# A mixture-of-experts layer whose expert blocks finish output rows themselves

### Which function is being tuned?

```python
x = x + hier_moe(rmsnorm(x, norm2_g), ...)
y = rmsnorm(x, norm_f_g)

def hier_moe(x, ...):
    pg = softmax(x @ w_rg + b_rg)                  # 4 groups, the best one is taken
    pe = softmax(expert logits of that group)      # 4 experts, the best two are taken
    y = 0
    for e in range(16):
        hid = silu(x @ w_gate[e]) * (x @ w_up[e])  # 1024 -> 512
        y = y + gates[..., e:e + 1] * (hid @ w_down[e])   # 512 -> 1024
    return y
```

### Which lines change?

- The sums `z_d` are stored with four floats more behind each quarter row; the first of them counts how many experts have added to the token, and is zeroed at the start.
- Each block fetches its tokens' sums (`fetch_base`: 128 rows of full width, and up to 32 tokens more by quarters) into one buffer `Z`, adds gate times result straight from the accumulation banks (`sums`), writes rows whose count is 0 back (`keep_sums`), and norms all rows and stores those whose count is 1 to the output (`rows_out`, `store_rows`). Rows that don't belong get an index out of bounds. There is no accumulating DMA, and no pass over tiles behind the blocks.
- In the down product the block's first 128 tokens are the stationary operand and 512 output columns stream; tokens above 128 go to four groups of 32 rows of one bank, a quarter of the columns each.
- Block sizes change from 150, 150, six of 130, 135, 135, 140, 140 and four of 150 to 150, 150, five of 128, 136, 136, 140, 140, three of 150 and two of 128 at the end.
- Routing ranks the logits by comparing all pairs in a table (`routing`), in place of three rounds of first maximum; parts of the last two tiles' mixer and routing steps stand in another order, and `x` after the mixer is stored to `z_d` with one transfer in place of four.

```diff
 GpSimd, one turn of the loop
-            def turn(k, r, first=False):
-                load_ids(row_of(k + 3))
-                add_block(k, r, 7 * k + 2, first)
-                fetch_block(k + 3, 7 * k + 6)
+            def turn(j, n, longer, more=True):
+                if more:
+                    load_ids(row_of(j + 3))
+                keep_sums(j, n, longer)
+                if more:
+                    fetch_block(j + 3)
+                sums_kept(j, n, longer)
+                pool.wait_ge(out_ready, j)
+                fetch_base(j + 1)
+                store_rows(j, n)
...
+            def fetch_block(j):
+                pool.wait_ge(ids_in, 16 * j)
+                pool.wait_ge(xt_raw, NP + j - 2)
+                stand(4)
+                add_quarter()
+                pool.wait_ge(idt_ready, j)
+                stand(1)
+                gather_tokens([gathered] * NP)
...
+            def fetch_base(j):
+                pool.wait_ge(gi_ready, j)
+                stand(2)
+                g.indirect_dma_start(out=Z[:, 0:NQ, :].rearrange("p q d -> p (q d)"), out_offset=None, in_=z_d,
+                                     in_offset=bass.IndirectOffsetOnAxis(ap=gi[:, 0:1].bitcast(U32), axis=0)).then_inc(base_in, 16)
+                g.indirect_dma_start(out=Z[:, NQ, :], out_offset=None, in_=z_q,
+                                     in_offset=bass.IndirectOffsetOnAxis(ap=gi[:, 1:2].bitcast(U32), axis=0)).then_inc(base_in, 16)
...
 ScalarE, one block
+            def finish(j, n):
+                act.preload_act_table_set("natural_log_exp_and_others")
+                act.wait_ge(y_read, j + 1)
+                last = a.activation(scrap[:, 0:D].rearrange("p (q d) -> p q d", q=NQ), body, ACT.Square, accum_out=fs[:, 0, 0:1])
+                if n > P:
+                    for q in range(NQ):
+                        last = a.activation(scrap4[0:32, q * PIECE:(q + 1) * PIECE], Z[32 * q:32 * q + 32, NQ, 0:PIECE], ACT.Square,
+                                            accum_out=ss4[:, q:q + 1])
...
+                a.activation(fs[:, 2, 0:w], fs[:, 1, 0:w], ACT.Exp, scale=-0.5).then_inc(fs0, 1)
+                act.preload_act_table_set("silu_and_others")
+            def block_of(j, n, more=True):
+                silus(j, n)
+                if more:
+                    act.wait_ge(y_read, j + 1)
+                    load_tokens(row_of(j + 1))
+                finish(j, n)
...
 VectorE, one block
+            def finish(j, n, longer, more=True):
+                places_of(j, n)
+                sums(j, n)
+                rows_out(j, n, longer)
+                if more:
+                    units_of(j + 1)
+            def block_of(j, n, longer):
+                gather_turn(j)
+                products(j, n)
+                gather_scale(j)
+                finish(j, n, longer)
...
 TensorE, one block
+                gate_up(j, N)
+                pe.wait_ge(y_read, j)
...
+                    if N > P:
+                        for k in ks:
+                            for q in range(NQ):
+                                mm(B[YS][32 * q:32 * q + N - P, 0:PIECE], hid[:, k, P:N], wd[:, k, q * PIECE:(q + 1) * PIECE],
+                                   k == 0, k == KF - 1)
+                    for c, b in enumerate(YB):
+                        for k in ks:
+                            last = mm(B[b][:, :], hid[:, k, 0:P], wd[:, k, c * (D // 2):(c + 1) * (D // 2)], k == 0, k == KF - 1)
```

More of the change, by code:

```diff
@@ L57, in hymba_step @@
     CAP = MAXB * BLOCK
-    SLOTS = ((30, 1), (30, 1), (26, 6), (27, 2), (28, 2), (30, 2))
+    SLOTS = ((BLOCK, 1), (BLOCK, 1), (P, 5), (136, 2), (140, 2))
     NS = sum(n for _, n in SLOTS)
-    SIZES = [NP * r for r, n in SLOTS for _ in range(n)] + [BLOCK] * (NE - NS)
+    LR, FX = P, NE - 2
+    SIZES = [n for n, count in SLOTS for _ in range(count)] + [BLOCK] * (FX - NS) + [LR] * 2
+    SHORT = SIZES[:FX].count(P)
     NB = 2 * NE + 1
@@ L219, in hymba_step @@
         PICKB = ((2, 0, 3), (3, 3, 6), (0, 6, 8))
[L223 to L237, removed]
+        room = wout[:, 4:6, :].rearrange("p a b -> p (a b)")
+        Z = room[:, 0:(NQ + 1) * ZP].rearrange("p (q d) -> p q d", q=NQ + 1)
+        nfq = room[:, (NQ + 1) * ZP:(NQ + 1) * ZP + PIECE]
+        yo = room[:, (NQ + 1) * ZP + PIECE:(NQ + 1) * ZP + 2 * PIECE]
+        nfg, yt = wout[:, 6, :], wout[:, 7, :]
+        scrap = hT[:, :, :].rearrange("p k t -> p (k t)")
+        scrap4 = h2T[:, :, :].rearrange("p k t -> p (k t)")
+        few = mixT[:, :, :].rearrange("p k t -> p (k t)")
+        tok = few[:, 0:4].rearrange("p (a n) -> p a n", n=2)
+        ug, gi, u, gap, out_of_range, us, ub = (few[:, 4 + 2 * n:6 + 2 * n] for n in range(7))
+        gi = gi.bitcast(I32)
+        zi = few[:, 18:20].bitcast(I32)
+        osi = few[:, 20:24].bitcast(I32)
+        own = few[:, 24:28].bitcast(I32)
+        ss4 = few[0:32, 28:32]
+        seen = Z[:, 0:NQ + 1:NQ, PIECE]
+        body = Z[:, 0:NQ, 0:PIECE]
         B = [ctx.enter_context(nc.psum_tensor(f"bank{i}", [P, 512], F32)) for i in range(8)]
@@ L263, in hymba_step @@
         first = [sem(f"first{c}") for c in range(NP)]
[L264 to L270, removed]
+        tok_in, gi_ready, base_in, idx_ready = sem("tok_in"), sem("gi_ready"), sem("base_in"), sem("idx_ready")
+        took, y_read, z_main, z_over = sem("took"), sem("y_read"), sem("z_main"), sem("z_over")
+        squared, summed, fs0, out_ready = sem("squared"), sem("summed"), sem("fs0"), sem("out_ready")
+        out_main, out_over, seen_zeroed, nf_in = sem("out_main"), sem("out_over"), sem("seen_zeroed"), sem("nf_in")
+        row_step, logged = sem("row_step"), sem("logged")
         xp_ready, pick_ready, picked = sem("xp_ready"), sem("pick_ready"), sem("picked")
@@ L407, in _ @@
                 after(sp, "x1_ready", 2 * (t + 1))
[L408 to L411, removed]
+                sp.dma_start(z_d[START[t]:START[t] + R, :].rearrange("p (q d) -> p q d", q=NQ)[:, :, 0:PIECE],
+                             xbuf[0:R, t % 4, :].rearrange("p (q d) -> p q d", q=NQ)).then_inc(S["x1_stored"], 16)
                 after(sp, "xn2_ready", t + 1)
@@ L438, in _ @@
                 for half in range(2):
-                    sp.wait_ge(*((d0_used, j) if half == 0 else (dn_done, 3 * j)))
+                    sp.wait_ge(*((d0_used, j) if half == 0 else (dn_done, 2 * j)))
                     load_down(e, half)
[L443 to L448, removed]
             after(sp, "stores", 16 * 8)
@@ L591, in _ @@
                     scatter(i - 2)
+            side = [0]
             def stand(c):
+                c += side[0]
                 g.tensor_tensor(pad[:, c:c + 1], pad[:, 0:1], pad[:, 0:1], ALU.mult)
[L597 to L625, removed]
+            def fetch_block(j):
+                pool.wait_ge(ids_in, 16 * j)
                 pool.wait_ge(xt_raw, NP + j - 2)
@@ new lines, in indices_read, with keep_sums @@
+            def indices_read(j, longer):
+                pool.wait_ge(out_over, 32 * longer)
+                stand(7)
+                pool.wait_ge(out_main, 32 * (j - 1))
+                stand(8)
+            def keep_sums(j, n, longer):
+                pool.wait_ge(y_read, j + 1)
+                pool.wait_ge(idx_ready, j)
+                stand(6)
+                if longer is not None:
+                    indices_read(j, longer)
+                g.tensor_copy(own, osi).then_inc(took, 1)
+                stand(3)
+                g.indirect_dma_start(out=z_d, out_offset=bass.IndirectOffsetOnAxis(ap=zi[:, 0:1].bitcast(U32), axis=0),
+                                     in_=Z[:, 0:NQ, :].rearrange("p q d -> p (q d)"), in_offset=None,
+                                     bounds_check=TOK - 1, oob_is_err=False).then_inc(z_main, 16)
+                if n > P:
+                    g.indirect_dma_start(out=z_q, out_offset=bass.IndirectOffsetOnAxis(ap=zi[:, 1:2].bitcast(U32), axis=0),
+                                         in_=Z[:, NQ, :], in_offset=None,
+                                         bounds_check=NQ * TOK - 1, oob_is_err=False).then_inc(z_over, 16)
@@ new lines, in sums_kept, with store_rows @@
+            def sums_kept(j, n, longer):
+                pool.wait_ge(z_main, 16 * j)
+                if n > P:
+                    pool.wait_ge(z_over, 16 if longer is None else 16 * (longer + 1))
+            def store_rows(j, n):
+                pool.wait_ge(took, j)
+                stand(5)
+                for c, (dst, rows) in enumerate(((y_prompt[0], SEQ), (y_sample[0], DEC))):
+                    g.indirect_dma_start(out=dst, out_offset=bass.IndirectOffsetOnAxis(
+                        ap=own[:, 2 * c:2 * c + 1].bitcast(U32), axis=0), in_=yt, in_offset=None,
+                        bounds_check=rows - 1, oob_is_err=False).then_inc(out_main, 16)
+                    if n > P:
+                        g.indirect_dma_start(out=dst.rearrange("t (q d) -> (t q) d", q=NQ), out_offset=bass.IndirectOffsetOnAxis(
```

(180 more changed lines are left out.)

466 lines of the change are left out of this document (205 added, 261 removed).

### What did one profiled run look like?

The page is one execution under the profiler, slowest core; times in us unless marked ns, Lnnn a source line. Parts: engine busy times, 40 slices in busy tenths (PEclk is TensorE's granted clock), DMA queues, the critical chain, the costliest instruction groups (busy, mean ns, idle before and its releaser), DMA issues.

```text
span 939.7 us, 16689 instructions
## 1 busy us (share of the span) xinstructions
PE 880.8 (94%) x6339; PEld 755.1 (80%) x6339; DVE 431.1 (46%) x1166; ACT 154.5 (16%) x456; POOL 374.6 (40%) x576
## 2 busy tenths in 40 slices
PE   5989999999999999999989799999999999999960
PEld 3974987869588695886945699999999999999920
DVE  3144474645646456463557843333333333333264
ACT  2031212121311213111131210000000000000071
POOL 4040031210302103021150258767767776777524
PEclk9989999999999999999999899999999999999985
DMA  9930203030110301003027389999999999999883
GB/s 328 280 151 1 68 1 80 12 79 1 28 52 1 79 1 34 25 1 57 1 62 291 71 294 299 327 352 335 360 346 333 327 322 326 315 319 314 248 305 115
DMA packets 90039, 163.15 MB, mean 174 GB/s; under 512 B 48887, under 2 KB 59027, under 8 KB 81770
## 3 DMA queue, kind: packets, MB, share of 16 engines
q1 hardware_dynamic: 70062, 136.43, 41.5%
q0 software_dynamic: 17728, 25.28, 11.2%
q10 hardware_dynamic: 2188, 0.59, 0.3%
HBM read 139.83 MB, written 25.87 MB: 176 GB/s over the span
## 4 chain that ended last, share of the span: by engine, by line
PE 51%; DMA 16%; issue 11%; POOL 11%; DVE 9%; ACT 1%; POOLq 1%; DVEq 0%; SPq 0%; ACTq 0%
PE bank L1527 48%; DMA z_d<-wout,win 12%; POOL z_d L599 7%; DVE wout L1443 2%; POOL wout L551 2%; PE bank L1532 1%; DVE wout L1436 1%; DVE win L1482 1%; DMA wout<-h_d,idt 1%; DMA h2T<-z_d 1%; DVE win L1407 1%; PE bank L1732 0%; DMA xbuf<-in_x_prompt 0%; POOL pad L595 0%; PE bank L1645 0%
## 5 line engine op out<-in xcount | busy, mean ns | idle before, releaser
L1527 PE MATMUL bank<-wout,win 128*128 128x150 f32 (+3 forms) x2048 | 246.3, 282 | 1.1 <-DVE wout L1129 1.1
L1527 PEld LDWEIGHTS bank<-wout,win 128*128 128x128 f32 x2048 | 244.7, 190 | 1.2 <-DVE wout L1129 1.2
L1527 PE MATMUL bank<-hT,win 128*128 128x128 f32 (+1 forms) x1536 | 182.9, 279 | 0.0
L1527 PEld LDWEIGHTS bank<-hT,win 128*128 128x128 f32 x1536 | 178.6, 192 | 1.5 <-issue 1.2
L1527 PE MATMUL bank<-win 128*128 128x130 f32 (+5 forms) x1024 | 137.3, 294 | 2.7 <-DVE win L1428 1.4
L599 POOL DMA_INDIRECT z_d<-wout,win x75 | 125.2, 1669 | 27.1 <-issue 26.8
L1527 PEld LDWEIGHTS bank<-win 128*128 128x128 f32 (+2 forms) x1024 | 125.5, 191 | 12.3 <-issue 10.3
L1527 PE MATMUL bank<-win,hT 128*128 128x260 f32 (+3 forms) x512 | 122.2, 417 | 3.0 <-DVE xbuf L1247 1.5
L1527 PE MATMUL bank<-wout,mixT 128*128 128x512 f32 (+1 forms) x384 | 116.8, 487 | 1.8 <-ACT mixT L845 1.7
L1527 PEld LDWEIGHTS bank<-win,hT 128*128 128x128 f32 (+1 forms) x512 | 77.1, 173 | 43.0 <-issue 34.1
L1436 DVE STREAM_TRANSPOSE wout<-bank 128x480 f32<-128x480 f32 (+1 forms) x45 | 25.1, 603 | 156.7 <-DMA z_d<-wout,win 155.2
(11 more groups left out here) (308 smaller groups left out, 812.0 us busy)
## 6 DMA issues: line engine op xcount, KB each, us to landing
win<-in_w_gate SPq DMA_DIRECT2D x32, 1024.0 KB, 6.3
win<-in_w_up SPq DMA_DIRECT2D x32, 1024.0 KB, 9.2
win<-in_w_down SPq DMA_DIRECT2D x32, 1024.0 KB, 10.6
win<-in_w_in SPq DMA_DIRECT2D x4, 2048.0 KB, 20.1
xbuf<-in_x_prompt SPq DMA_DIRECT2D x8, 512.0 KB, 3.8
wout<-in_w_out SPq DMA_DIRECT2D x1, 4096.0 KB, 15.6
z_d<-xbuf SPq DMA_DIRECT2D x32, 128.0 KB
h_d<-xn SPq DMA_DIRECT2D x8, 512.0 KB, 2.7
```

The source lines that it names most:

```text
L1527: return nc.tensor.matmul(out, lhsT, rhs, start=first, stop=last)
```

### How fast was the old version?

| | before |
|---|---|
| median of 3 runs | 939.91 us |
| profiled execution: span | 939.7 us |
| PE busy | 880.8 us (94%) |
| DVE busy | 431.1 us (46%) |
| ACT busy | 154.5 us (16%) |
| POOL busy | 374.6 us (40%) |
| DMA moved | 163.15 MB, 90,039 packets, 48,887 of them under 512 B |

### What did the forecast say?

The prediction took a serial loop through the other engines, longer than TensorE's matmuls per block, to bound the kernel: 939.9 + 57 - 10 - 18 = 969 us. It predicted 967 us, range 932 to 996.

### What happened to the run time?

The kernel now needs 9.6% more time.

The kernel with the change takes 1029.98 us (median of 4 runs, 1027.22 to 1031.25) against 940.01 us before (median of 4): ratio 1.0956, 95% interval 1.0938 to 1.0973. It is 90 us slower. The profiled execution has a span of 1025.3 us.

What follows compares the result with a forecast made beforehand.

Steps and rivals of the forecast that it cites:

- +57: Expert loop: TensorE held 8 times 4.5 and 5 times 4.2 us by the serial loop, +57 us.
- -10: Last two blocks skip the token fetch; the start and matmuls give a little: -10 us together.
- -18: Ending: 31.6 us shrinks to about 14 us, as only one block's rows remain: -18 us.
- TensorE sets the pace before: Expert loop before: TensorE busy for all of 40 us shown; afterwards a series loop through other engines holds it.
- 24.5 us of matmuls: Expert loop: TensorE's own time for a 150-token block, in proportion to 21.3 us at 130 tokens.
- about 9 us: Loop, from sums added: square, root, scale, with ScalarE's id load and table switch, about 9 us.
- 10.2: Loop, after the rows: transpose 2.5 us, then fetching tokens 7.7 us.
- 7.9 had been put: Loop, fetching sums: one 1.3 us gather, then a second one that needs 6.6 us to land.
- Matmul time falls by 5 us: Down product: 8 times 512 streamed columns replace 32 times 128; 5 us less matmul time over 16 blocks.
- The way to the other side: Loop: long-row gathers land quickly, ScalarE takes 4 us, loop stays under matmuls: about 918 us; faster 0.22.

### Why was the prediction right in direction and too small?

The main cause of the 90 us is a loop of steps in series, once per block, that is longer than a block's matmuls. The sums of one block are added; its rows are squared and scaled; VectorE then transposes the next tokens; GpSimd gathers tokens for 7.9 us; only then does it fetch the next block's sums, into the one buffer that there is; and when those have landed the next additions may start. This took 30.9 us a block over the 13 blocks from the second to the fourteenth, where TensorE before needed 22.6 us a block with hardly a pause. What shows it: with the fetch of sums moved ahead of the token gathers on GpSimd, and nothing else changed, the kernel took 978.4 us in place of 1030.0. With 1.43 us of work that nobody uses put ahead of the fetch, 13 times, it took 20.0 us more. In 14 of the 16 blocks VectorE stood idle until the sums had landed, 141 us in all. Once the fetch was moved ahead, the landing of the write-back took the gathers' place in the loop: GpSimd waited for it (6.74 us in one block) before it might fetch. With the write-back left out as well the kernel took 953.6 us; left out in the change's own order, it saved only 5 us.

In the two profiled executions the difference comes apart into four pieces: the 13 blocks took 107.6 us more (401.8 against 294.2), the second block began 1.8 us sooner, the last two blocks, now of 128 tokens in place of 150, took 5.6 us less (49.4 against 55.0), and the time behind the last matmul 14.6 us less. Together that is +85.6 us, the difference of the two spans (the medians differ by 90). The forecast had +57 for the first, -10 for the start, the last two blocks and the matmuls, and -18 for the ending: the loop carries nearly all of the miss.

Point by point:

- *TensorE sets the pace before, and a loop through the other engines will set it after.* Right. TensorE waited 64.8 us for VectorE's products, which stand behind the rows, and no other engine was full.
- *The loop: 29 us for a block of over 128 tokens, 25.5 for one of 128; +57 us.* This step failed: it was +107.6 us. Eight handovers of 29 us and five of 25.5, from one block's additions to the next one's, are 359.5 us; they took 401.25, 42 us more. (The other 8 us are in the base: the forecast set 24.5 us of matmuls against all eight longer blocks, 302.5 us for the 13, where the kernel before took 294.2.) The term that failed is the way from the additions to the transpose, with squares, root, scaling, id loads and table switch. It was put at about 9 us, and 5.5 for 128 tokens. It took 11.7 to 12.8 us in the longer blocks, 12.0 on average, and 8.5 to 11.6 us in those of 128, 9.9 on average: 46 us over the 13. From the transpose to the fetch, 10.8 us in place of 10.2 added 7 more, and the sums landed sooner (5.4 to 8.7 us from the first gather, 6.8 on average, where 7.9 had been put), which took 14 away and so hid part of the miss.

  The 9 us were read off the old ending, from the square at 917.48 us to the scaled row at 926.59. That stretch holds no id load and no table switch. It does hold a wait: ScalarE's exponential was done at 919.19, and VectorE, still writing other tiles, took it up at 923.00 (timeline of the kernel before):

```profile
915.43 7.65 DVE L1482 SCALAR_TENSOR_TENSOR win<-xbuf,fs,wout 128x256 f32<-128x256 f32 x8
...
918.99 0.20 ACT L967 ACTIVATE fs<-fs 128x2 f32<-128x2 f32 x1
...
923.00 0.24 DVE L1471 TENSOR_SCALAR fs<-fs 128x2 f32<-128x2 f32 x1
```

  So the row priced other work than the loop's. In the loop 3.9 us passed from the end of the additions to the first square (687.02 to 690.89), in which ScalarE issues two id loads and switches its table, 1.28 us; in a block of 150 the squares, root and scaling then took 7.4 us (875.78 to 883.16). In a block of 128 the rows were done sooner, 7.9 us after the additions, but VectorE next needed the ids, which had been asked for only after the additions. In three of the five such blocks they came later than the rows, by 1.9, 3.0 and 1.9 us. With the transpose put ahead of that wait the kernel took 1017.3 us, 12.7 less.

- *The last two blocks skip the token fetch, and with the start and the matmuls give back 10 us.* Nearly right in size: 7.4 us, from the start and the last two blocks.
- *Matmul time falls by 5 us.* Wrong: TensorE's busy time rose from 880.8 to 907.7 us. The 256 passes of 512 columns took 535 ns each, where 16 of them without a wait ahead took 7.03 us, 439 each; that is 25 us. The matmuls of the tokens above 128 took 22.9 us. Much of the rise lies beside the loop: in one block of 128 tokens the down product ended 4.3 us before the sums landed that the additions waited for (711.09 and 715.34).
- *The ending is 18 us shorter.* Nearly right: 31.6 became 17.0 us.
- *The way to the other side: with short gathers and 4 us on ScalarE the loop hides below the matmuls, 918 us.* The fetch did land sooner, but ScalarE's part was not 4 us: from the additions to its exponential 5.6 us passed in a block of 128 tokens and 8.1 in one of 150. Even with the fetch moved ahead and the write-back of sums left out the kernel took 953.6 us, so this design does not reach that time by the order on GpSimd alone.

What fills the gap between these 953.6 us and the 940 of before is not settled. VectorE's products behind the rows (14.6 us of waits) and 11 us more matmul time (892.2 us busy against 880.8) both showed; neither was run by itself. The gap is larger than it looks, as the ending is shorter in that kernel too (14.0 us against 31.6). A part of it shows in the new down product: for a block of 150 tokens it took TensorE 9.3 to 11.7 us there, and 8.35 before.

On the table switch the Trainium skill, page "ScalarE: Activation LUTs", section "What ACT_TABLE_LOAD costs", gives 1283 ns for the load and about 1380 ns more for a drain. The trace agrees on the load, 16 of them with a mean of 1283 ns. No second part shows here: in one block the load at 689.60 ends at 690.88 and the square starts at 690.89.

### What carries over to other kernels?

When a pass at the end is folded into a loop, write down the new chain from one iteration's result to the next one's, through every engine's order of work, and compare it with the iteration. Include the small loads that are asked for late: here their landing stood in the chain of some blocks. Price a step from rows that hold that step and nothing else. One buffer between a read and a write of the same DRAM rows makes write, landing, fetch and landing one trip, and what else the issuing engine does in between can be added to it in full, even when that engine is two thirds idle.

### What did the runs show of the hardware?

A wait of TensorE also slows the matmuls behind it. The windows view of the kernel after, around one wait of the loop and at the end (the last three numbers are granted clock, DMA share and GB/s):

```profile
680.20:694.60 14.40, 14.40 (x129) 14.26 (x127) 3.50 (x12) 4.66 (x8) 5.48 (x11) 1.00 0.89 297
694.70:701.40 6.70, 0.00 (x0) 0.00 (x0) 3.40 (x7) 0.06 (x1) 0.23 (x2) 0.87 1.00 408
701.50:710.90 9.40, 9.39 (x16) 4.08 (x17) 3.69 (x9) 0.32 (x2) 7.45 (x10) 0.73 0.42 130
...
1001.30:1008.20 6.90, 6.90 (x18) 2.83 (x16) 2.14 (x11) 1.56 (x2) 1.19 (x5) 1.00 0.18 67
```

After 14.4 us at 1.00 (2.4 GHz) and 6.85 us without work, the 16 passes of the down product had a granted clock of 0.73, a mean of time at 2.4 and at 1.2 GHz, and took 9.59 us; their weight loads came 0.85 us apart at first and 0.43 us apart from 706.6 us on. At the end, with matmuls right ahead of them, the same 16 took 7.03 us at 1.00.

Two loads of ids, 256 rows of 8 bytes, took 9.4 us from the second one's issue (688.51) to VectorE's going on (697.94), with the DMA share at 1.00 in the stretch around that end; a gather of 128 rows of 4 KB and one of 128 rows of 1 KB in that same block took 5.9 us, and 5.4 to 8.7 us over the 13 blocks.
